# Local attention begun among the last state steps of a recurrent core

**Profile.** How to read it: one execution, slowest core, us unless ns; L and a number is a source line. 1 busy time by engine, 2 the same in 40 slices (tenths; PEclk the granted TensorE clock), 3 DMA queues, 4 the chain that set the end, 5 groups by cost and what they waited for, 6 DMA issues and landing times.

```text
span 2870.3 us, 38465 instructions
## 1 busy us (share of the span) xinstructions
PE 2793.1 (97%) x16326; PEld 2259.3 (79%) x16326; DVE 1451.1 (51%) x2394; ACT 1061.6 (37%) x1618; POOL 14.5 (1%) x30
## 2 busy tenths in 40 slices
PE   8988999999999999999999999999999999999997
PEld 6787688888887778888887888876788788888886
DVE  5834476552525666655346443274633444654433
ACT  5533453332324664433234222244333422432221
POOL 0000000000000000000000000001000000000000
PEclk9999999999999999999999999999999999999999
DMA  4200022222431002322223222236222222222221
GB/s 149 91 5 3 30 88 96 96 93 91 140 119 45 1 1 74 107 92 96 95 81 102 90 95 96 95 112 118 78 85 78 73 90 94 88 96 96 95 90 66
DMA packets 68861, 238.84 MB, mean 83 GB/s; under 512 B 7976, under 2 KB 10536, under 8 KB 68180
## 3 DMA queue, kind: packets, MB, share of 16 engines
q1 hardware_dynamic: 62064, 220.41, 22.7%
q10 hardware_dynamic: 6628, 15.98, 2.5%
HBM read 228.23 MB, written 6.03 MB: 82 GB/s over the span
## 4 chain that ended last, share of the span: by engine, by line
PE 92%; DVE 4%; ACT 3%; issue 1%; DMA 0%; ACTq 0%; SPq 0%; DVEq 0%
PE psum L153 23%; PE psum L155 23%; PE psum L154 23%; PE psum L1269 3%; PE psum L1248 2%; PE psum L1256 2%; PE psum L199 2%; PE psum L823 2%; PE psum L200 2%; PE psum L207 1%; PE psum L1790 1%; PE psum L176 1%; PE psum L175 1%; PE psum L174 1%; PE psum L1968 1%
## 5 line engine op out<-in xcount | busy, mean ns | idle before, releaser
L153 PE MATMUL psum<-x_hi,w_hi 128*128 128x512 f32 x2120 | 856.4, 404 | 0.1
L155 PE MATMUL psum<-x_hi,w_lo 128*128 128x512 f32 x2120 | 840.3, 396 | 0.0
L154 PE MATMUL psum<-x_lo,w_hi 128*128 128x512 f32 x2120 | 839.9, 396 | 0.0
L128 DVE TENSOR_TENSOR w_lo<-raw,w_hi 128x1024 fp32r<-128x1024 f32 x409 | 499.8, 1224 | 359.0 <-ACT w_hi L121 358.7
L121 ACT ACTIVATE w_hi<-raw 128x1024 fp32r<-128x1024 f32 x409 | 427.8, 1049 | 344.2 <-DMA raw<-w_down 84.6
L153 PEld LDWEIGHTS psum<-x_hi,w_hi 128*128 128x128 f32 x2120 | 399.4, 188 | 103.3 <-issue 7.1
L154 PEld LDWEIGHTS psum<-x_lo,w_hi 128*128 128x128 f32 x2120 | 399.7, 189 | 99.3 <-issue 5.3
L155 PEld LDWEIGHTS psum<-x_hi,w_lo 128*128 128x128 f32 x2120 | 399.3, 188 | 97.2
L153 PE MATMUL psum<-h_hi,w_hi 128*128 128x512 f32 x616 | 244.2, 396 | 0.0
L154 PE MATMUL psum<-h_lo,w_hi 128*128 128x512 f32 x616 | 244.2, 396 | 0.0
L155 PE MATMUL psum<-h_hi,w_lo 128*128 128x512 f32 x616 | 244.2, 396 | 0.0
(11 more groups left out here) (408 smaller groups left out, 3318.2 us busy)
## 6 DMA issues: line engine op xcount, KB each, us to landing
raw<-w_up SPq DMA_DIRECT2D x88, 512.0 KB, 3.2
raw<-w_down SPq DMA_DIRECT2D x44, 512.0 KB, 3.2
raw<-w_f1up SPq DMA_DIRECT2D x44, 512.0 KB, 3.2
raw<-w_f2up SPq DMA_DIRECT2D x44, 512.0 KB, 3.2
raw<-w_qkv SPq DMA_DIRECT2D x36, 512.0 KB, 3.3
raw<-w_blend SPq DMA_DIRECT2D x28, 512.0 KB, 3.2
raw<-w_f1down SPq DMA_DIRECT2D x22, 512.0 KB, 3.2
raw<-w_f2down SPq DMA_DIRECT2D x22, 512.0 KB, 3.2
```

The lines of the kernel that those rows point to most:

```text
L128: dve.tensor_tensor(self.w_lo[u % SLOTS][:], self.raw[u % SLOTS][:], self.w_hi[u % SLOTS][:].bitcast(F32), ALU.subtract).then_inc(self.lo_ ...
L153: pe.matmul(bank[:], hi, x_hi[:, kk], start=kk == 0, stop=False)
L154: pe.matmul(bank[:], hi, x_lo[:, kk], start=False, stop=False)
L155: mm = pe.matmul(bank[:], lo, x_hi[:, kk], start=False, stop=kk == kt - 1)
```

**Starting point.**

| what | value |
|---|---|
| time, median of 3 | 2868.61 us (2864.35 to 2872.7) |
| time of the profiled execution | 2872.09 us |
| span of its profile | 2870.3 us |
| TensorE matmul busy | 2793.1 us (97%) |
| VectorE busy | 1451.1 us (51%) |
| ScalarE busy | 1061.6 us (37%) |
| chain that ended last | PE 92%, DVE 4%, ACT 3%, issue 1% |

**Task.**

```python
def hybrid_swa_rwkv(h, w_in, w_out, sinks, ...):
    z = h @ w_in
    q, k, v = split_cols(z[..., :SWA_COLS], (SWA_Q_COLS, SWA_KV_COLS, SWA_KV_COLS))
    o_a = swa_sink_attention(q, k, v, sinks, alibi_slopes(SWA_HEADS))
    o_b = rwkv7_time_mix(z[..., SWA_COLS:], ...)
    return jnp.concatenate([o_a, o_b], axis=-1) @ w_out

def swa_sink_attention(q, k, v, sinks, slopes):
    ...
    s = jnp.where(valid, q_k - slopes * dist, -jnp.inf)
    m = jnp.maximum(jnp.max(s, axis=-1, keepdims=True), sink)
    p = jnp.exp(s - m)
    p = p / (jnp.sum(p, axis=-1, keepdims=True) + jnp.exp(sink - m))
    ...

def rwkv7_time_mix(z, ...):
    ...
    def step(S, inp):
        r_t, w_t, k_t, v_t, kk_t, a_t = inp
        sa = jnp.einsum('bhij,bhj->bhi', S, kk_t)
        S = S * w_t[:, :, None, :] - sa[..., None] * (kk_t * a_t)[:, :, None, :] + v_t[..., None] * k_t[:, :, None, :]
        return S, jnp.einsum('bhij,bhj->bhi', S, r_t)
    ...
```

**Change tried.** The turning of the values becomes a step "Wt" of the core, after the first of the last four state steps. The core's rotation of bank pairs is moved by three, so that Wt writes banks 0 and 1, the second last-four state step banks 2 and 3. Behind the second of these steps TensorE makes the scores of part 0, behind the third those of part 1. VectorE negates the sinks after the first, and takes the least values of parts 0 and 1 after the second and third. ScalarE loads the table of exponentials after the copy of Wt, and makes the exponentials of parts 0 and 1 before it waits for the core's end. The clearing of the ones beside the values waits for the core's last "Y2" in place of the core's end. TensorE and VectorE wait for the core's end before part 2.

```diff
-        self.steps += [("S", ch) for ch in range(2 * TT - 4, 2 * TT)]
+        last = [("S", ch) for ch in range(2 * TT - 4, 2 * TT)]
+        self.steps += last[:1] + [("Wt", TT)] + last[1:]
...
-            db, s = k.db[n % 4], m.set[tt % 2]
+            db, s = k.db[(n + 3) % 4], m.set[tt % 2]
...
+            elif name == "Wt":
+                for t in range(TT):
+                    mm = pe.transpose(db[:, 0, t * P:(t + 1) * P], z[:, 5, tokens(t)], k.ident[:])
+                mm.then_inc(made, 1)
...
                 mm.then_inc(made, 1)
+                if ch == 5:
+                    wait_taken(pe, ("Wt", TT))
+                    local.phase.scores(pe, 0)
+                if ch == 6:
+                    wait_taken(pe, ("S", 5))
+                    local.phase.scores(pe, 1)
...
+            elif name == "Wt":
+                keep(local.vt[:].rearrange("p (s v) -> p s v", v=HD + 1)[:, :, 0:HD], db[:, 0].rearrange("p (s v) -> p s v", v=HD))
...
+                if ch == 4:
+                    local.negate_sinks(dve)
+                if ch in (5, 6):
+                    local.phase.mins(dve, ch - 5)
...
-        for p in range(min(2, N)):
-            scores(p)
+        for p in range(begun, min(2, N)):
+            scores(pe, p)
...
             act.preload_act_table_set(LN_EXP)
-        before(act)
+        if not begun:
+            before(act)
...
         for p in range(min(2, N)):
             exps(p)
+        if begun:
+            before(act)
...
-        for p in range(min(2, N)):
-            mins(p)
+        for p in range(begun, min(2, N)):
+            mins(dve, p)
...
-    paired_attention(k, mem, groups, parts, ready, sem, head, guest)
+    mem.phase = paired_attention(k, mem, groups, parts, ready, sem, head, guest, begun=2)
```

More of the change, by code:

```diff
@@ L784, in engine, with rwkv_core @@
         return "dve" if step[0] in DVE_STEPS else "act"
-def rwkv_core(k, z, mem, before, sem):
+def rwkv_core(k, z, mem, before, sem, local):
     made, taken = sem("core_made"), {e: sem(f"core_taken_{e}") for e in ("act", "dve")}
@@ L1044, in dve, with spared @@
                       s.y2[:, chunk].rearrange("p (t n) -> p t n", t=4))
+                if ch == 4:
+                    local.negate_sinks(dve)
+                if ch in (5, 6):
+                    local.phase.mins(dve, ch - 5)
+    def spared(eng):
+        eng.wait_ge(made, order.at[("Y2", TT - 1)] + 1)
     phase = Phase(act=act, dve=dve, pe=pe)
+    phase.spared = spared
     phase.done = lambda eng: [eng.wait_ge(taken[e], order.total[e]) for e in order.total]
@@ L1178, in __init__, with paired_attention @@
         self.tile, self.t, self.slots, self.gates, self.sinks = tile, t, slots, gates, sinks
-def paired_attention(k, mem, groups, parts, before, sem, head, guest=None):
+def paired_attention(k, mem, groups, parts, before, sem, head, guest=None, begun=0):
     score, low, prob, turned, copied, mixed, taken, own, back, high, lowered = (
@@ L1238, in wait_turn_bank, with scores, mins @@
         return turn_bank[n % 2]
+    def scores(pe, p):
+        slot = score_bank[p % 2]
+        if p >= 2:
+            pe.wait_ge(prob, p0 + probs[p - 2])
+        for half, q, keys, n, at in parts[p].scores:
+            mm = pe.matmul(slot[half][:, at:at + n], q, keys, start=True, stop=True)
+        mm.then_inc(score, 1)
+    def mins(dve, p):
+        slot = score_bank[p % 2]
+        dve.wait_ge(score, s0 + p + 1)
+        base = l0 + (lows[p - 1] if p else 0)
+        for n, (half, size, at, _, table, scale, least) in enumerate(parts[p].items):
+            i = base - l0 + n
+            dve.tensor_tensor_reduce(out=slot[half][:, at:at + size], in0=slot[half][:, at:at + size], in1=table, scale=scale,
+                                     scalar=least, op0=ALU.add, op1=ALU.min, accum_out=mem.mn[:, i:i + 1]).then_inc(low, 1)
     def pe(pe):
         before(pe)
[L1243 to L1249, removed]
         def turns(p):
@@ L1281, in back_to_features @@
                 mm.then_inc(back, 1)
-        for p in range(min(2, N)):
-            scores(p)
+        for p in range(begun, min(2, N)):
+            scores(pe, p)
         for p in range(N + 2):
             if p + 2 < N:
-                scores(p + 2)
+                scores(pe, p + 2)
             if p < N:
@@ L1348, in dve @@
         before(dve)
[L1350 to L1357, removed]
         def settle(p):
@@ L1397, in lower @@
                                   ALU.subtract).then_inc(lowered, 1)
-        for p in range(min(2, N)):
-            mins(p)
+        for p in range(begun, min(2, N)):
+            mins(dve, p)
         for p in range(N + 2):
             if p + 2 < N:
-                mins(p + 2)
+                mins(dve, p + 2)
             if 0 <= p - 1 < N:
@@ L1408, in dve, with swa, negate_sinks @@
                 guest.dve(dve, p)
[L1410 to L1441, removed]
+    phase = Phase(pe=pe, act=act, dve=dve)
+    phase.scores, phase.mins = scores, mins
+    k.phases.append(phase)
     return phase
-def swa(k, z, mem, before, sem, head, guest):
+def swa(k, z, mem, core, sem, head, guest):
     bias_done, ones_done = sem("swa_bias"), sem("swa_ones")
-    turn = turn_values(k, [([z[:, 5, t * P:(t + 1) * P] for t in range(TT)], mem.vt[:])], before, sem, spread=True)
-    k.phases.append(turn)
     def clear(pool):
-        before(pool)
+        core.spared(pool)
         pool.memset(mem.vt[:].rearrange("p (s v) -> p s v", v=HD + 1)[:, :, HD:HD + 1], 1.0).then_inc(ones_done, 1)
         pool.wait_ge(ones_done, 1)
-    def sinks(dve):
-        before(dve)
+    k.phases.append(Phase(pool=clear))
+    def negate_sinks(dve):
         dve.wait_ge(mem.loaded, 16 * 2)
         dve.tensor_scalar(mem.nsink[:], mem.nsink[:], -1.0, None, ALU.mult).then_inc(bias_done, 1)
-    k.phases.append(Phase(dve=sinks, pool=clear))
+        dve.wait_ge(bias_done, 1)
+    mem.negate_sinks = negate_sinks
     groups, parts = [], []
@@ L1479, in ready @@
     def ready(eng):
-        before(eng)
-        turn.done(eng)
+        core.done(eng)
         eng.wait_ge(ones_done, 1)
-        eng.wait_ge(bias_done, 1)
-    paired_attention(k, mem, groups, parts, ready, sem, head, guest)
+    mem.phase = paired_attention(k, mem, groups, parts, ready, sem, head, guest, begun=2)
 NG, NH = 4, 16
@@ L2365, in build @@
         k.phases.append(Phase(pool=clear))
-        core = rwkv_core(k, z0, L0, prelude.done, sem)
+        core = rwkv_core(k, z0, L0, prelude.done, sem, S)
         k.phases.append(core)
@@ L2378, in build @@
         head = EarlyHead(k, g, (4, 5, 6, 7, 0, 1, 2, 3), hybrid_ready)
-        swa(k, z0, S, core.done, sem, head, rout)
+        swa(k, z0, S, core, sem, head, rout)
         norm = residual(k, g, mix_m, "mix_post0", "ffn_pre0", sem, head=head)
```

**Predicted.** No engine was taken as full; a chain of waits between engines bounds the time. 5.00 - 0.4 - 0.15 gives about 4.4 us, plus 0.8 for the clock about 5.2 us: 2863.4 us, 8 in 10 between 2858.5 and 2868.0.

**Effect.**

| | before | after |
|---|---|---|
| time, median of 11 runs each | 2866.37 us (2863.84 to 2872.70) | 2858.36 us (2853.76 to 2862.93) |
| time of the profiled execution | 2872.09 us | 2854.86 us |
| its span | 2870.3 us | 2853.1 us |
| TensorE matmul busy | 2793.1 us | 2780.3 us |
| VectorE busy | 1451.1 us | 1450.4 us |

The account below looks back on a forecast made before the run.

Parts of the forecast that it names:

- the opening of the attention: Between the core's last addition and part 2's scores: 5.00 us moved into idle places, about 4.4 us net gain.
- forecast 0.15: Behind the core's end: TensorE's issue costs some 0.15 us, taken off the 5.00 us.
- forecast 0.4: Last state addition: VectorE's least values of part 1 ahead of it make it about 0.4 us later.
- the inserted matmuls fit TensorE's gaps of 1.07 us: State steps: turning (1.09 us) and two parts' scores (longer 1.22 us), at clock 0.50, should fit or nearly.
- the gain reaches the end: Behind the opening: everything follows in a chain, so the net gain of about 4.4 us should reach the end.
- the clock's term: TensorE has less idle time, so its clock may not fall to 0.50: 1 to 2 us more, counted 0.8.
- The feared other side: State steps delayed half a microsecond or more, low clock into dense attention: about 2873 us; slower by over 0.3%: 0.03.

**Why the prediction was right in direction and too small.**

The main cause of the measured outcome: the change made the kernel 8.0 us faster (2866.37 to 2858.36 us), and more than half of what the traces show of it is TensorE's granted clock, not the moved work. This is shown by a kernel in which nothing was moved and only TensorE's idle places were filled with matmuls that nobody reads: its clock stayed at 1.00 from the state steps to the output product, and that part of the program (from the first of the last four state steps to the first addition of the output product's results) took 84.29 us in place of 92.75. The changed kernel took 82.09 and 83.25 us there in its two traces, and 80.48 us when its later idle places were filled too, so that its clock stayed at 1.00: in the traces the moved work alone is worth 84.29 - 80.48 = 3.8 us, the clock 5.7 to 6.9 us. The other executions agree in the main. Where the two kernels were run side by side, the mean granted clock was 0.9915 for the kernel before (31 executions) and 0.9939 for the changed one (9), and within either kernel an execution with a mean clock lower by 0.001 was longer by 1.9 and 2.3 us. By an estimate from these figures 4.5 to 5.5 us of the 7.4 us between their mean times go with the clock.

- Forecast that the opening of the attention (turning, copy, table load, scores, least values, exponentials), 5.00 us behind the core's last addition, moves into idle places and wins 4.4 us net. This came out: the scores of part 2 now begin 0.10 us behind that addition (forecast 0.15), and the last four state steps became 0.19 us longer (forecast 0.4): 4.71 us. But that the size fits is partly luck, as 0.9 of the 4.71 us are the clock's: at a clock of 1.00 in both kernels the moved work is worth 3.8 us.
- Forecast that the inserted matmuls fit TensorE's gaps of 1.07 us, by durations taken at half clock (the 1.22 us taken for part 1's scores is a row of part 2, of the same shape). They fit with room: at full clock the turning took 0.66 us, the scores 0.49 and 0.70, and TensorE still waited 0.43 to 0.70 us ahead of each state step.
- Forecast that the gain reaches the end, as everything behind is a chain. It did, but the moved work does not always pay: with only the turning, the table load, the sinks and the clearing moved, the opening was 2.33 us shorter in the trace, the clock in the later attention was 0.76 in place of 0.89, and the time was that of the kernel before (ratio 0.9999, 0.9990 to 1.0007).
- The step that failed is the clock's term: "the clock may also not fall to 0.50 [...], which could give 1 to 2 us more; I count 0.8". In the two traces of the changed kernel the three stretches behind the opening (to the scores of part 5, to the output product, and to its first results), with the same work as before, were 2.1, 1.2 to 2.3 and 1.5 us shorter: 4.8 to 5.9 us. The prediction counted the first low stretch alone, and discounted even that. It left out the two others, in the later attention at about 310 and 324 us, of which the page before shows nothing (every slice of its clock reads 0.9 or more), but the windows view of the same trace does: 0.89 from 293 to 323 us. With 4.8 in place of 0.8 the sum would have been 9.2 us; the two measurements give 9.7 us (ratio 0.9966, 0.9959 to 0.9974) and 7.5 us (0.9974, 0.9964 to 0.9983). So the mechanism was named, and by the traces its size was wrong by a factor of six or more. The time fell 0.1 us below the range, but not by this alone: the forecast stood on a time before of 2868.61 us, from three executions, where eleven gave 2866.37. Of the 5.0 us between 2863.4 and 2858.36 us, 2.2 are this difference and 2.8 the larger gain. The gain is a little over 0.3% by the first ratio, which had been given a chance of 0.14, and a little under it by the second.
- The feared other side, a low clock that begins earlier and lasts into the attention's dense part, did not come with the whole change. In the one trace with the scores and least values left behind the core it did, yet the median was no slower (2866.44 us).

The Trainium skill, in "TensorE: Matmul & The Clock Gate", Part 1, calls the low clock the default, which activity releases. The traces agree: in the unchanged kernel the clock fell to 0.50 at the end of state steps in which TensorE was busy 4.19 of 7.85 us, and with the idle places filled (7.65 of 7.65 us) it did not fall there. The Trainium skill, on the same page under "Terms", puts the penalty at about the throttled time times the share of the clock that is lost. An estimate by that rule of the Trainium skill from the kernel before, whose state steps, opening and three stretches behind it had granted clocks of 0.95, 0.50, 0.77, 0.89 and 0.93 (each length times twice the clock that is missing, 7.85 x 0.10 + 5.00 x 1.00 + 9.78 x 0.46 + 46.01 x 0.22 + 24.11 x 0.14 = 23.8 us low, half of it lost) is 11.9 us; the measured cost was 8.46 us. It is less, as part of the low time passes while TensorE waits for other engines: the opening, all of it at 0.50, had TensorE busy for 2.74 of its 5.00 us, and at a clock of 1.00 it still took 4.29 us.

What stays open: with the opening's idle places filled alone, one trace showed 5.7 us less in this part of the program but the median only 2.2 us (ratio 0.9992, 0.9983 to 1.0001). How often each later low stretch comes in untraced executions is not known, and so the split between clock and moved work rests on one or two traces of each kernel and on the mean clocks above. The times of the two filled kernels fit it less well: their medians differ by 8.0 us (five executions each), where their traces put the moved work at 3.8 us. Their mean granted clocks, 0.9954 and 0.9962, leave a part of that to the clock elsewhere in the program, and the rest is not explained. They were also measured on another chip than the other experiments, and the kernel before was not traced beside them. That the changed kernel has one later low stretch and not two was seen in both its traces; whether the later ones depend on the opening, and why, is not shown.

**What to carry to other kernels.**

Where engines wait for each other in small steps, ask of every stretch of the trace what clock TensorE was granted there, and not only of the page's 40 slices: the unchanged kernel lost about 8.5 us to it in 93 us, while its mean clock read 0.99. Work moved into idle places wins twice when it also keeps TensorE busy (8.0 us), and may win nothing when it doesn't (ratio 0.9999 with the scores and least values left behind the core). A cheap test that tells the two apart is to fill the idle places with matmuls that nobody reads: without the change that took the kernel from 2870.26 to 2861.83 us, and with both, the change and the filling of the later idle places, it took 2853.82 us.

**What the runs showed of the hardware that was not expected.**

Filling alone was worth about as much as the change: 8.4 us between the medians (2870.26 to 2861.83 us), for 27 unread matmuls in the attention and 24 around its opening. And the low clock can last in dense work: with only the turning, the table load, the sinks and the clearing moved, the stretch from the scores of part 5 to the output product took 50.42 us in the one trace, at a mean granted clock of 0.76. From 307.40 to 324.40 us it was 0.50 although TensorE was busy 16.29 of these 17.00 us. The two kernels in which the clock stayed at 1.00 took 42.07 and 42.06 us for the stretch, with 27 matmuls more to do there.
